# A residual transformer-style block on eight cores: one Strassen partial sum moves from SBUF into the third PSUM bank, and two steps change engine

## The chip, the cores and the metric

The kernel runs on the 8 cores of one Trainium2 chip, each core on its own part of the tokens, with no exchange between them. The metric is device time in microseconds of the slowest core, as a median of runs. In the rows below PE is TensorE's matmul, PEld its weight load, DVE is VectorE, ACT is ScalarE, POOL is GpSimd, SP is SyncE. PSUM is the memory that TensorE writes, 8 banks of 128 x 512 float32; SBUF is the working memory (one tensor here, called arena). GpSimd's instructions here read and write SBUF alone.

## The reference, cut to what matters

For each of 4 x 2048 tokens of width 2048 (each core has 1024 tokens, as two halves of 512):

```python
h = rmsnorm(x, norm1_g)
b_a, c_a, v_a, v_b, g_a, g_b = jnp.split(h @ w_in, splits, axis=-1)
u = causal_depthwise_conv(c_a * v_a, conv_w, conv_b)
y_a = (b_a * u) @ w_a_out
y_b = per_group_linear(multiscale_pool(v_b)) * pool_scale
merged = sigmoid(g_a + gb[:D]) * y_a + sigmoid(g_b + gb[D:]) * y_b
x = x + merged @ w_o
h2 = rmsnorm(x, norm2_g)
x = x + (silu(h2 @ w_ffn_gate) * (h2 @ w_ffn_up)) @ w_ffn_down
return rmsnorm(x, final_g)
```

## The kernel before, in words

Nearly all large matrix products are done by Strassen's scheme with Winograd's sums: a 2 x 2 product of blocks by 7 block products instead of 8. The rest is done plainly. Weights and activations are bfloat16, sums are float32.

The work is a list of units, each with one weight load of 4096 columns: input projections in four kinds ("cv", "vb", "b", "gate"), then "wo" (the projection after the merge), then the feed-forward part, whose 44 hidden blocks are cut into chunks of 4, 8, 8, 8, 8, 8: "ff" units (gate and up products of one hidden block) and "dn" units (down products, added to x). The Strassen units are worked in groups. A group has 7 steps, each one block product: 8 matmuls of 128 x 128 by 512 columns in most units, and 4 matmuls in the 32 groups of the "dn" units (two groups to a unit, four units to a stage, four stages between stretches of "ff" units). There are 106 groups: 10 of cv, vb and b, 16 gate, 8 wo, 40 ff and 32 dn.

A group owns three PSUM banks X, Y, Z; the next group owns the other three (`parity`), so TensorE can go on while the other engines read. With M1, M2, ... for the block products, the steps before the change are: step 0 M1 into X, step 1 M2 into Y, step 2 M3 into Z, step 3 a product onto X, step 4 onto Y, step 5 onto Z, step 6 onto X. After a step other engines read its bank (functions `common`, `residual`, `c11`, `c22` and the loops that call them):

- after step 0 ScalarE copies X (M1) to a buffer tS;
- after step 1 VectorE writes tD = Y - tS (M2 - M1);
- after step 2 VectorE writes tS = Z + tD;
- after step 4 VectorE writes tS = tS - Y;
- after step 5 VectorE adds tD and Z (`c11`) in cv, vb, b, gate and ff groups; after step 6 it adds tS and X (`c22`);
- in the wo and dn groups (`residual`) each of these results is added to x in SBUF at once: from PSUM by VectorE, from tD and tS by GpSimd.

The next step that accumulates onto a bank waits until the reads of that bank are over. `run_group` sets the order: it emits step s of the group and behind it the readers of step s-1; readers of step 6 are carried into the next group behind its step 0 (here "the carried addition": in a dn group x += X, which has to follow GpSimd's addition to the same block of x). Each engine works its instructions strictly in this order:

```python
            def run_group(prods, urg, carry, left=0, extra=None):
                for s in range(7):
                    prods[s]()
                    ...
                    for c in (carry if s == 0 else urg[s - 1]):
                        c()
                    pump(-(-len(queue) // (7 - s + 7 * left)))
```

`pump` puts further VectorE work between: the sums of weights that the next unit needs (five per unit, 128 x 1024 bfloat16, here "weight sums") and sums of activations. In a dn unit the five weight sums stand behind steps 0 to 4 of its first group, and the second group has none. `Emitter.op` derives the waits from what each instruction reads and writes. It also has a rule for PSUM: an instruction that reads a bank waits for readers of that bank on other engines that stand before it:

```python
            if r.psum:
                toks += [t for t in r.r if t[0] is not own]
```

In wo groups ScalarE also squares each finished block of x, and GpSimd adds the squares up (`stat_hooks`): four more GpSimd additions per group, with two buffers tE for the squares.

Of the kernel before, what the change touches and what calls it, by code (L numbers as in the profile page):

```python
# [237 lines left out]
def build_nc():  # L238
# [12 lines left out]
    with ExitStack() as es:  # L251
# [137 lines left out]
        def program():  # L389
# [103 lines left out]
            PSPEC = [(0, "s5", "22", True), (1, "22", "s4", True), (2, "s1", "s1", True), (0, "11", "s3", False),  # L493
# [370 lines left out]
            for n in range(6, 16):  # L864
# [6 lines left out]
                if kind == "cv":  # L871
# [3 lines left out]
                    urg[3].append(lambda X=X, par=par: acopy(tE[par], bank(X), [r_bank[X]], [r_tE[par]]))  # L875
                    urg[5].append(c11(par, Z))
# [6 lines left out]
                elif kind == "b":  # L883
                    j0, j1 = 2 * idx, 2 * idx + 1
                    urg[3].append(lambda X=X, j0=j0: tt(bu[:, j0, 512:1024], bank(X), R3[0][:, 512:1024], ALU.mult,
# [9 lines left out]
                else:  # L895
# [69 lines left out]
            for n in range(16, 32):  # L965
# [6 lines left out]
                urg[3].append(lambda X=X, par=par, j=j: func(tE[par], bank(X), AF.Sigmoid, [r_bank[X], R["prm"]],  # L972
# [235 lines left out]
            for n in range(N0 + NPL, len(UNITS)):  # L1208
# [194 lines left out]
```

How the kernel before makes its waits and increments, by code:

```python
    def wait_tokens(self, engname, toks):  # L183
        if self.cur != engname:
            return
        need = {}
        for (s, v) in toks:
            if need.get(s, 0) < v:
                need[s] = v
        for s, v in need.items():
            if self.waited.get(s, 0) >= v:
                continue
            self.eng.wait_ge(s.h, v)
            self.waited[s] = v
# [13 lines left out]
    def op(self, engname, fn, reads=(), writes=(), sem=None, inc=1):  # L208
        toks = []
        own = self.engsem.get(engname)
        for r in reads:
            toks += r.w
            if r.psum:
                toks += [t for t in r.r if t[0] is not own]
        for w in writes:
            toks += w.w + w.r + w.pr
        if engname == "pe":
            toks = [t for t in toks if t[0] is not own]
        self.wait_tokens(engname, toks)
        ins = fn(self.eng) if self.cur == engname else None
        s = sem if sem is not None else self.engsem[engname]
        s.count += inc
        if ins is not None:
            ins.then_inc(s.h, inc)
        tok = (s, s.count)
        for r in reads:
            r.r.append(tok)
        for w in writes:
            if w.r:
                w.pr = w.r
                w.r = []
                w.w = [tok]
            else:
                w.w.append(tok)
        return tok
```

## Time and profile before

| what | value |
|---|---|
| median of 3 runs | 1492.33 us (1492.06 to 1493.19) |
| span of the profiled execution, slowest core (first to last instruction) | 1491.0 us |
| spans of the eight cores | 1485.5 to 1491.0 us |
| PE busy | 1427.2 us, 96% |
| DVE busy | 1077.1 us, 72% |
| ACT busy | 289.7 us, 19% |
| POOL busy | 275.7 us, 18% |

The profiled execution has a span and no time of its own beside it; the median of the runs is 1.3 us longer than its span, which is what lies before the first and behind the last instruction. Matmuls overlap in the records (each 380 ns long, with a shorter distance from one to the next), so a busy TensorE is not proof of a full one; how long one step really takes is read from the distance of repeated events.

### The profile page before, as it was taken

How to read it: one execution, taken by the hardware profiler on the slowest of the kernel's cores; microseconds unless marked ns; L12 is line 12 of the kernel's file. 1: busy time of each engine (PE TensorE's matmuls, PEld its weight loads, DVE VectorE, ACT ScalarE, POOL GpSimd, SP SyncE). 2: the span in 40 equal slices, each digit the busy share in tenths (PEclk: the TensorE clock that was granted, in tenths of full speed). 3: DMA queues.
4: the chain of work that ended last, by engine and by line, in shares of the span. 5: the costliest groups of instructions: out<-in, count | busy, mean ns of one | idle time of the engine just before them, and what ended most of it. 6: DMA issues, size and time to landing. Idle time of an engine off the chain costs nothing.

```text
span 1491.0 us, 19797 instructions; the slowest of 8 cores (1485.5 to 1491.0 us)
## 1 busy us (share of the span) xinstructions
PE 1427.2 (96%) x6727; PEld 645.6 (43%) x6862; DVE 1077.1 (72%) x1674; ACT 289.7 (19%) x474; POOL 275.7 (18%) x287
## 2 busy tenths in 40 slices
PE   8999999999999999999999999999999999999993
PEld 3444444444444444444444344434443444344441
DVE  4877788666677678476767976797679766976444
ACT  4521111122122223330011011101111111011143
POOL 0200000000000046520000420042004200420075
PEclk9999999999999999999999999999999999999996
DMA  9835426345544495534444444444444444444425
GB/s 235 166 64 91 78 52 103 66 76 85 95 79 83 75 264 116 92 57 85 85 85 85 85 85 85 85 85 86 85 85 85 81 89 86 82 79 91 87 55 201
DMA packets 26162, 143.04 MB, mean 96 GB/s; under 512 B 3024, under 2 KB 3280, under 8 KB 11472
## 3 DMA queue, kind: packets, MB, share of 16 engines
q0 software_dynamic: 17568, 116.40, 44.4%
q1 hardware_dynamic: 8496, 25.37, 5.0%
q8 instruction: 56, 0.92, 0.2%
q14 instruction: 42, 0.34, 0.1%
HBM read 249.77 MB, written 8.39 MB: 173 GB/s over the span
## 4 chain that ended last, share of the span: by engine, by line
PE 85%; DVE 5%; issue 5%; POOL 1%; ACT 1%; DMA 1%; POOLq 0%; DVEq 0%; SPq 0%; ACTq 0%
PE ps L416 72%; PE ps L624 8%; DVE arena L397 4%; PE ps L1274 2%; PE ps L1189 2%; POOL arena L397 1%; PE ps L571 1%; DMA arena<-x_t 1%; ACT arena L407 1%; DVE arena L403 1%; PE ps L595 0%; ACT ps L407 0%; ACT L407 0%; DVEq L193 0%; POOLq L251 0%
## 5 line engine op out<-in xcount | busy, mean ns | idle before, releaser
L416 PE MATMUL ps<-arena 128*128 128x512 bf16 x5250 | 1163.6, 380 | 31.3 <-DVE arena L397 24.0
L416 PEld LDWEIGHTS ps<-arena 128*128 128x128 bf16 x5360 | 521.4, 98 | 670.4 <-issue 57.4
L397 DVE TENSOR_TENSOR arena<-ps,arena 128x512 f32<-128x512 f32 (+2 forms) x660 | 451.2, 699 | 259.6 <-PE ps L416 186.5
L397 DVE TENSOR_TENSOR arena<-arena 128x1024 bf16<-128x1024 bf16 (+6 forms) x721 | 489.3, 710 | 17.6 <-ACT arena L407 7.6
L397 POOL TENSOR_TENSOR arena<-arena 128x512 f32<-128x512 f32 (+1 forms) x161 | 210.0, 1317 | 221.7 <-DVE arena L397 162.4
L437 POOL DMA_DIRECT2D arena<-wpack x105 | 57.0, 543 | 809.9 <-PE ps L416 527.9
L400 ACT COPY arena<-ps 128x512 f32<-128x512 f32 (+1 forms) x134 | 74.1, 560 | 432.1 <-PE ps L416 352.1
L624 PE MATMUL ps<-arena 128*128 128x512 bf16 x624 | 139.8, 379 | 1.7 <-POOL arena L397 0.5
L407 ACT ACTIVATE arena<-arena 128x512 f32<-128x512 f32 (+1 forms) x139 | 85.5, 625 | 243.9 <-DVE arena L397 202.7
L397 DVE TENSOR_TENSOR arena<-arena,ps 128x512 f32<-128x512 f32 x106 | 72.5, 684 | 77.8 <-PE ps L416 77.8
L624 PEld LDWEIGHTS ps<-arena 128*128 128x128 bf16 x640 | 62.3, 98 | 79.9 <-issue 8.1
L407 ACT ACTIVATE arena<-arena,prm 128x512 f32<-128x512 f32 (+2 forms) x94 | 69.8, 754 | 97.0 <-DVE arena L397 85.7
L407 ACT ACTIVATE arena<-ps 128x512 f32<-128x512 f32 x50 | 29.7, 597 | 207.0 <-PE ps L416 185.8
L403 DVE SCALAR_TENSOR_TENSOR arena<-arena,prm,ps 128x512 bf16<-128x512 f32 (+1 forms) x72 | 49.0, 740 | 27.4 <-ACT ps L407 19.2
L1274 PE MATMUL ps<-arena 128*128 128x512 bf16 x251 | 55.2, 379 | 0.3
L407 ACT ACTIVATE arena<-ps,prm 128x512 f32<-128x512 f32 x32 | 22.0, 687 | 160.2 <-PE ps L416 101.1
L446 POOL DMA_DIRECT2D arena<-wpack x16 | 8.5, 530 | 173.9 <-PE ps L416 173.9
L1274 PEld LDWEIGHTS ps<-arena 128*128 128x128 bf16 x256 | 25.1, 98 | 30.5 <-issue 0.6
L571 PE MATMUL ps<-arena,ones 128*128 128x512 f32 (+1 forms) x42 | 23.0, 667 | 8.5 <-DVE arena L397 3.9
L403 DVE SCALAR_TENSOR_TENSOR arena<-arena,prm 128x1024 f32<-128x1024 f32 (+1 forms) x20 | 21.2, 1070 | 10.6 <-ACT arena L407 8.3
L1189 PE MATMUL ps<-arena 128*128 128x512 bf16 x125 | 27.6, 379 | 0.2
L403 DVE SCALAR_TENSOR_TENSOR arena<-ps,prm,arena 128x512 f32<-128x512 f32 x32 | 23.8, 743 | 0.0
(28 smaller groups left out, 104.2 us busy)
## 6 DMA issues: line engine op xcount, KB each, us to landing
arena<-wpack POOLq DMA_DIRECT2D x106, 1024.0 KB, 9.4
arena<-x_t SPq DMA_DIRECT2D x8, 1024.0 KB, 15.0
arena<-x_t SPq DMA_DIRECT2D x16, 512.0 KB, 14.9
out<-arena SPq DMA_DIRECT2D x32, 256.0 KB, 2.9
arena<-wpack POOLq DMA_DIRECT2D x16, 320.0 KB, 4.1
arena<-x_t SPq DMA_DIRECT2D x1, 128.0 KB, 2.6
prm<-sparams SPq DMA_DIRECT2D x1, 64.0 KB, 2.8
pos_sb<-pos SPq DMA_DIRECT2D x1, 8.0 KB, 12.0
```

The lines of the kernel that those rows point to most:

```text
L397: em.op(eng, lambda e: e.tensor_tensor(out=out, in0=a, in1=b, op=op), reads, writes)
L400: em.op("act", lambda e: e.copy(out=out, in_=a), reads, writes)
L403: em.op(eng, lambda e: e.scalar_tensor_tensor(out=out, in0=a, scalar=s, in1=b, op0=op0, op1=op1), reads, writes)
L407: em.op("act", lambda e: e.activation(out=out, in_=a, func=f, **kw), reads, writes)
L416: ins = e.matmul(out, lhs(k), rhs(k), start=(start and k == 0), stop=(k == n - 1), skip_group_check=True)
L437: em.op("pool", lambda e: e.dma_start(out=ba(RAW[rsl(n)], sz), in_=wpack[:, off:off + sz]), writes=list(rawq(n).values()), sem=s_slot[rsl( ...
L446: em.op("pool", lambda e: e.dma_start(out=exb[j % 2], in_=wpack[:, off:off + sz]), writes=[r_ex[j % 2]], sem=s_ex[j % 2], inc=16)
L571: em.op("pe", lambda e: e.matmul(out, ones[:, :], rhs, start=start, stop=stop, skip_group_check=True), [R["ones"]] + reads, writes)
L624: ins = e.matmul(bank(B), q[w + ("1" if k < 8 else "2")][:, k % 8, :], mv(k), start=(k == 0), stop=(k == 15), skip_group_check=True)
L1189: ins = e.matmul(bank(B + h), w[:, e_, k % 2, g, k // 2, :], actv(slots[k // 2], "%d%d" % (k % 2 + 1, h + 1)), start=(k == 0), stop=(k == ...
L1274: ins = e.matmul(bank(B), w[:, k, :], actv(slots[k // 2], op), start=(k == 0), stop=(k == 7), skip_group_check=True)
```

## The change

The order of the block products becomes step 0 M1 into X, step 1 M2 into Y, step 2 a product onto X, step 3 M3 onto Z, and 4 to 6 as before. VectorE writes M2 - M1 into bank Z itself, and steps 3 and 5 accumulate on it. ScalarE copies Z out to tS after step 3. The separate additions tS = Z + tD and `c11` are gone; X is read after step 2 instead of step 3. In `residual` the addition of tD by GpSimd is gone, and the addition of Y to x, VectorE's before, is a ScalarE copy of Y to tD and a GpSimd addition.

```diff
-            PSPEC = [(0, "s5", "22", True), (1, "22", "s4", True), (2, "s1", "s1", True), (0, "11", "s3", False),
+            PSPEC = [(0, "s5", "22", True), (1, "22", "s4", True), (0, "11", "s3", False), (2, "s1", "s1", False),
                      (1, "s2", "11", False), (2, "s7", "s7", False), (0, "s6", "s6", False)]
...
                     0: [lambda: acopy(tS[par], bank(X), [r_bank[X]], [r_tS[par]])],
-                    1: [lambda: tt(tD[par], bank(Y), tS[par], ALU.subtract, [r_bank[Y], r_tS[par]], [r_tD[par]])],
-                    2: [lambda: tt(tS[par], bank(Z), tD[par], ALU.add, [r_bank[Z], r_tD[par]], [r_tS[par]])],
-                    3: [],
+                    1: [lambda: tt(bank(Z), bank(Y), tS[par], ALU.subtract, [r_bank[Y], r_tS[par]], [r_bank[Z]])],
+                    2: [],
+                    3: [lambda: acopy(tS[par], bank(Z), [r_bank[Z]], [r_tS[par]])],
                     4: [lambda: tt(tS[par], tS[par], bank(Y), ALU.subtract, [r_tS[par], r_bank[Y]], [r_tS[par]])],
...
                 urg = common(par, bk)
-                urg[2].append(addx(0, j, tD[par], [r_tD[par]], "pool"))
-                urg[3].append(addx(1, j, bank(X), [r_bank[X]]))
-                urg[4].append(addx(0, j + 8, bank(Y), [r_bank[Y]]))
+                urg[2].append(addx(1, j, bank(X), [r_bank[X]]))
+                urg[4].append(lambda: acopy(tD[par], bank(Y), [r_bank[Y]], [r_tD[par]]))
+                urg[4].append(addx(0, j + 8, tD[par], [r_tD[par]], "pool"))
                 urg[4].append(addx(1, j + 8, tS[par], [r_tS[par]], "pool"))
                 urg[5].append(addx(0, j, bank(Z), [r_bank[Z]]))
                 urg[6].append(addx(1, j + 8, bank(X), [r_bank[X]]))
...
-                    urg[3].append(lambda X=X, par=par: func(tE[par], bank(X), AF.Silu, [r_bank[X]], [r_tE[par]]))
-                    urg[5].append(c11(par, Z))
-                    urg[5].append(lambda par=par: func(tD[par], tD[par], AF.Silu, [r_tD[par]], [r_tD[par]]))
+                    urg[2].append(lambda X=X, par=par: func(tE[par], bank(X), AF.Silu, [r_bank[X]], [r_tE[par]]))
+                    urg[5].append(lambda Z=Z, par=par: func(tD[par], bank(Z), AF.Silu, [r_bank[Z]], [r_tD[par]]))
```

The cv, vb, b and gate loops change as the ff loop does (cv and vb: a ScalarE copy of Z where `c11` stood; b: the multiplication reads Z itself). Per group VectorE has two instructions fewer. Over the program VectorE goes from 1674 to 1462 instructions and ScalarE gains 153 copies (one of Z in each of 106 groups, one of Y in each of 40 wo and dn groups, seven more in cv and vb); TensorE's and GpSimd's counts stay.

First place: VectorE in a dn unit, from the carried addition of the group before to the middle of the unit's first group. In these rows sm1 is ScalarE's count, sm2 VectorE's own, sm3 TensorE's, sm4 GpSimd's, sm65 to sm67 weight loads; the 128x1024 rows are weight sums. Before (the first row ends with the carried addition):

```order
L397 TENSOR_TENSOR arena<-ps,arena 128x512 [waits sm3,sm4] x2
L397 TENSOR_TENSOR arena<-arena 128x1024 [waits sm65]
L397 TENSOR_TENSOR arena<-arena 128x1024
L397 TENSOR_TENSOR arena<-ps,arena 128x512 [waits sm3,sm1]
L397 TENSOR_TENSOR arena<-arena 128x1024
L397 TENSOR_TENSOR arena<-ps,arena 128x512 [waits sm3,sm2]
L397 TENSOR_TENSOR arena<-arena 128x1024
L397 TENSOR_TENSOR arena<-ps,arena 128x512 [waits sm3]
L397 TENSOR_TENSOR arena<-arena 128x1024 [waits sm2]
L397 TENSOR_TENSOR arena<-arena,ps 128x512 [waits sm2,sm3]
```

The same place now:

```order
L397 TENSOR_TENSOR arena<-ps,arena 128x512 [waits sm3,sm4]
L397 TENSOR_TENSOR arena<-arena 128x1024 [waits sm67]
L397 TENSOR_TENSOR arena<-arena 128x1024
L397 TENSOR_TENSOR ps<-ps,arena 128x512 [waits sm3,sm1]
L397 TENSOR_TENSOR arena<-arena 128x1024
L397 TENSOR_TENSOR arena<-ps,arena 128x512 [waits sm3]
L397 TENSOR_TENSOR arena<-arena 128x1024 [waits sm2] x2
L397 TENSOR_TENSOR arena<-arena,ps 128x512 [waits sm1,sm3]
```

The carried addition and two weight sums still stand ahead of the subtraction, which now writes ps; the addition tS = Z + tD is gone, and tS - Y waits for ScalarE (the copy of Z) besides TensorE.

Second place: TensorE in the dn groups, 4 matmuls to a step. Before, from step 6 of one group to step 5 of the next:

```order
L416 MATMUL ps<-arena 128x512 [waits sm2]
L416 MATMUL ps<-arena 128x512 x15
L416 MATMUL ps<-arena 128x512 [waits sm1]
L416 MATMUL ps<-arena 128x512 x3
L416 MATMUL ps<-arena 128x512 [waits sm2]
L416 MATMUL ps<-arena 128x512 x3
L416 MATMUL ps<-arena 128x512 [waits sm2]
L416 MATMUL ps<-arena 128x512 x3
```

Now, from step 2 of one group to step 2 of the next:

```order
L416 MATMUL ps<-arena 128x512 [waits sm1]
L416 MATMUL ps<-arena 128x512 x3
L416 MATMUL ps<-arena 128x512 [waits sm2]
L416 MATMUL ps<-arena 128x512 x7
L416 MATMUL ps<-arena 128x512 [waits sm1]
L416 MATMUL ps<-arena 128x512 x3
L416 MATMUL ps<-arena 128x512 [waits sm2]
L416 MATMUL ps<-arena 128x512 x11
L416 MATMUL ps<-arena 128x512 [waits sm1]
L416 MATMUL ps<-arena 128x512 x3
```

Before, TensorE ran steps 6, 0, 1, 2 (16 matmuls) behind one wait, then waited for ScalarE at step 3 and for VectorE at steps 4, 5 and 6. Now it waits for ScalarE at step 2, for VectorE's write of Z at step 3, for ScalarE's copy of Z at step 5, and for VectorE at step 6.

Third place: GpSimd in one dn unit of two groups, between two weight loads. Before, its four additions waited for VectorE alone:

```order
L437 DMA arena<-wpack 128x4096 [waits sm66,sm3]
L397 TENSOR_TENSOR arena<-arena 128x512 [waits sm2] x4
L437 DMA arena<-wpack 128x4096 [waits sm67,sm3]
L397 TENSOR_TENSOR arena<-arena 128x512 [waits sm2] x4
L437 DMA arena<-wpack 128x4096 [waits sm65,sm3]
```

Now:

```order
L437 DMA arena<-wpack 128x4096 [waits sm66,sm3]
L397 TENSOR_TENSOR arena<-arena 128x512 [waits sm1,sm4]
L397 TENSOR_TENSOR arena<-arena 128x512 [waits sm2]
L397 TENSOR_TENSOR arena<-arena 128x512 [waits sm1,sm4]
L397 TENSOR_TENSOR arena<-arena 128x512 [waits sm2]
L437 DMA arena<-wpack 128x4096 [waits sm67,sm3]
```

In each group the first addition (of Y, through tD) now waits for ScalarE's copy, and the second (of tS, on the block of x that the carried addition also writes) stands directly behind it in GpSimd's order.

## Rows read from the trace of the kernel before

**Rows 1.** The page: busy time of each engine, and the costliest matmul group.
```profile
PE 1427.2 (96%) x6727; PEld 645.6 (43%) x6862; DVE 1077.1 (72%) x1674; ACT 289.7 (19%) x474; POOL 275.7 (18%) x287
...
L416 PE MATMUL ps<-arena 128*128 128x512 bf16 x5250 | 1163.6, 380 | 31.3 <-DVE arena L397 24.0
```
**Rows 2.** Windows: stretch, length, busy PE, PEld, DVE, ACT, POOL, PEclk, DMA, GB/s.
```profile
885.00:957.00 72.00, 71.68 (x329) 32.61 (x334) 49.86 (x88) 10.88 (x18) 3.02 (x6) 1.00 0.48 88
968.20:1022.10 53.90, 49.73 (x221) 21.17 (x225) 50.89 (x79) 4.69 (x8) 23.36 (x20) 1.00 0.43 79
200.00:218.00 18.00, 15.92 (x106) 7.61 (x106) 14.20 (x23) 2.56 (x5) 0.53 (x1) 1.00 0.34 60
258.00:276.00 18.00, 14.41 (x54) 5.81 (x53) 12.03 (x19) 4.69 (x6) 0.53 (x1) 0.81 0.14 23
```
**Rows 3.** Timeline of ScalarE, ff: start us, us, instruction [idle before <-releaser].
```profile
885.44 0.59 ACT L400 COPY arena<-ps 128x512 f32<-128x512 f32 x1 [2.08 <-PE ps L416]
...
897.47 0.59 ACT L400 COPY arena<-ps 128x512 f32<-128x512 f32 x1 [2.02 <-PE ps L416]
...
909.56 0.59 ACT L400 COPY arena<-ps 128x512 f32<-128x512 f32 x1 [2.02 <-PE ps L416]
```
**Rows 4.** Timeline of ScalarE, dn stage: the copy of X in three groups.
```profile
1003.88 0.59 ACT L400 COPY arena<-ps 128x512 f32<-128x512 f32 x1 [6.53 <-PE ps L416]
1009.92 0.59 ACT L400 COPY arena<-ps 128x512 f32<-128x512 f32 x1 [5.46 <-PE ps L416]
1017.04 0.59 ACT L400 COPY arena<-ps 128x512 f32<-128x512 f32 x1 [6.53 <-PE ps L416]
```
**Rows 5.** Timeline, VectorE and GpSimd, end of one dn group, start of the next.
```profile
1007.24 0.69 DVE L397 TENSOR_TENSOR arena<-arena,ps 128x512 f32<-128x512 f32 x1 [0.17 <-PE ps L416]
...
1008.07 1.27 POOL L397 TENSOR_TENSOR arena<-arena 128x512 f32<-128x512 f32 x1 [1.00 <-DVE arena L397]
...
1009.44 0.69 DVE L397 TENSOR_TENSOR arena<-ps,arena 128x512 f32<-128x512 f32 x1 [0.32 <-POOL arena L397]
...
1010.05 1.28 DVE L397 TENSOR_TENSOR arena<-arena 128x1024 bf16<-128x1024 bf16 x2
1011.25 0.68 DVE L397 TENSOR_TENSOR arena<-ps,arena 128x512 f32<-128x512 f32 x1
```
**Rows 6.** Timeline of a cv group, from the carried additions to the subtraction.
```profile
161.29 0.96 PE L595 MATMUL ps<-halo,arena 128*128 128x16 bf16 x32
...
161.63 1.29 DVE L397 TENSOR_TENSOR arena<-ps,arena 128x512 f32<-128x512 f32 x2 [1.10 <-PE ps L416]
...
163.02 0.69 DVE L397 TENSOR_TENSOR arena<-arena 128x512 f32<-128x512 f32 x1
163.81 1.24 ACT L407 ACTIVATE arena<-arena,prm 128x1024 f32<-128x1024 f32 x1 [6.86 <-DVE arena L397]
...
167.76 0.68 DVE L397 TENSOR_TENSOR arena<-ps,arena 128x512 f32<-128x512 f32 x1
```
**Rows 7.** Timeline of a wo group: ScalarE's last square, GpSimd, ScalarE's next copy.
```profile
589.44 0.63 ACT L407 ACTIVATE arena<-arena 128x512 f32<-128x512 f32 x1 [1.04 <-POOL arena L397]
589.88 2.50 POOL L397 TENSOR_TENSOR arena<-arena 128x512 f32<-128x512 f32 x2
589.98 0.57 ACT L400 COPY arena<-ps 128x512 f32<-128x512 f32 x1
```
**Rows 8.** Timeline, first dn group of a stage: the subtraction, the step behind it.
```profile
971.36 0.68 DVE L397 TENSOR_TENSOR arena<-ps,arena 128x512 f32<-128x512 f32 x1
...
972.18 1.02 PE L416 MATMUL ps<-arena 128*128 128x512 bf16 x4 [0.56 <-DVE arena L397]
```
**Rows 9.** Timeline of VectorE in the ff group of the first copy: its subtraction.
```profile
887.96 0.68 DVE L397 TENSOR_TENSOR arena<-ps,arena 128x512 f32<-128x512 f32 x1
```
**Rows 10.** Timeline of PE: two long waits before step 4 (a cv and a gate group).
```profile
209.00 5.34 PE L416 MATMUL ps<-arena 128*128 128x512 bf16 x23 [1.90 <-DVE arena L397]
...
262.49 2.72 PE L416 MATMUL ps<-arena 128*128 128x512 bf16 x6 [3.37 <-DVE arena L397]
```

More of the change, by code:

```diff
@@ L536, in common @@
                 }
-            def c11(par, Z, dst=None, rdst=None):
-                dst, rdst = (tD[par], r_tD[par]) if dst is None else (dst, rdst)
-                return lambda: tt(dst, bank(Z), tD[par], ALU.add, [r_bank[Z], r_tD[par]], [rdst])
             def c22(par, X, dst=None, rdst=None):
@@ L874, in program @@
                     urg[0].append(lambda s=s: halo_cv(6 + s, s))
-                    urg[3].append(lambda X=X, par=par: acopy(tE[par], bank(X), [r_bank[X]], [r_tE[par]]))
-                    urg[5].append(c11(par, Z))
+                    urg[2].append(lambda X=X, par=par: acopy(tE[par], bank(X), [r_bank[X]], [r_tE[par]]))
+                    urg[5].append(lambda Z=Z, par=par: acopy(tD[par], bank(Z), [r_bank[Z]], [r_tD[par]]))
                     urg[6] += [c22(par, X),
@@ L884, in program @@
                     j0, j1 = 2 * idx, 2 * idx + 1
-                    urg[3].append(lambda X=X, j0=j0: tt(bu[:, j0, 512:1024], bank(X), R3[0][:, 512:1024], ALU.mult,
+                    urg[2].append(lambda X=X, j0=j0: tt(bu[:, j0, 512:1024], bank(X), R3[0][:, 512:1024], ALU.mult,
                                                         [r_bank[X], r_R3[0]], [R["bu"]]))
@@ L888, in program @@
                                                         [r_bank[Y], r_R3[1]], [R["bu"]]))
-                    urg[5].append(c11(par, Z))
-                    urg[5].append(lambda par=par, j0=j0: tt(bu[:, j0, 0:512], tD[par], R3[0][:, 0:512], ALU.mult,
-                                                            [r_tD[par], r_R3[0]], [R["bu"]]))
+                    urg[5].append(lambda Z=Z, j0=j0: tt(bu[:, j0, 0:512], bank(Z), R3[0][:, 0:512], ALU.mult,
+                                                        [r_bank[Z], r_R3[0]], [R["bu"]]))
                     urg[6].append(c22(par, X))
@@ L899, in program @@
                                                         [r_V[s]]))
-                    urg[3].append(lambda X=X: acopy(V1[0][:, 528:1040], bank(X), [r_bank[X]], [r_V[0]]))
+                    urg[2].append(lambda X=X: acopy(V1[0][:, 528:1040], bank(X), [r_bank[X]], [r_V[0]]))
                     urg[4].append(lambda Y=Y: acopy(V1[1][:, 16:528], bank(Y), [r_bank[Y]], [r_V[1]]))
-                    urg[5].append(c11(par, Z, V1[0][:, 16:528], r_V[0]))
+                    urg[5].append(lambda Z=Z: acopy(V1[0][:, 16:528], bank(Z), [r_bank[Z]], [r_V[0]]))
                     urg[6].append(c22(par, X, V1[1][:, 528:1040], r_V[1]))
@@ L971, in program @@
                 prep(n + 1)
-                urg[3].append(lambda X=X, par=par, j=j: func(tE[par], bank(X), AF.Sigmoid, [r_bank[X], R["prm"]],
+                urg[2].append(lambda X=X, par=par, j=j: func(tE[par], bank(X), AF.Sigmoid, [r_bank[X], R["prm"]],
                                                              [r_tE[par]], bias=PW(j)))
@@ L975, in program @@
                                                              [r_gB[par]], bias=PW(16 + j)))
-                urg[5].append(c11(par, Z))
-                urg[5].append(lambda par=par, j=j: func(tD[par], tD[par], AF.Sigmoid, [r_tD[par], R["prm"]],
-                                                        [r_tD[par]], bias=PW(j)))
+                urg[5].append(lambda Z=Z, par=par, j=j: func(tD[par], bank(Z), AF.Sigmoid, [r_bank[Z], R["prm"]],
+                                                             [r_tD[par]], bias=PW(j)))
                 urg[6].append(c22(par, X))
@@ L1221, in program @@
                     ra = r_act[slot]
-                    urg[3].append(lambda X=X, par=par: func(tE[par], bank(X), AF.Silu, [r_bank[X]], [r_tE[par]]))
-                    urg[5].append(c11(par, Z))
-                    urg[5].append(lambda par=par: func(tD[par], tD[par], AF.Silu, [r_tD[par]], [r_tD[par]]))
+                    urg[2].append(lambda X=X, par=par: func(tE[par], bank(X), AF.Silu, [r_bank[X]], [r_tE[par]]))
+                    urg[5].append(lambda Z=Z, par=par: func(tD[par], bank(Z), AF.Silu, [r_bank[Z]], [r_tD[par]]))
                     urg[6].append(c22(par, X))
```

## The prediction, made before the changed kernel was run

> **What bounds the kernel now.** I read the page first: TensorE is busy for 1427.2 of 1491.0 us, VectorE for 1077.1, and the large matmul group waited 31.3 us in all, 24.0 of them for VectorE [rows 1]. So at most some 30 us can be won by shorter waits, and the question is where waits arise. The windows split the time: in an ff stretch TensorE is busy for 71.68 of 72 us with VectorE at 49.86, in a dn stage for 49.73 of 53.90 with VectorE at 50.89 [rows 2]. The ff stretch is bound by TensorE alone, the dn stage by VectorE and what it waits for.
>
> The length of a step comes from repeated events. ScalarE's copy of X comes once a group; in ff two copies lie 12.09 us apart (897.47 to 909.56) [rows 3], so a step of 8 matmuls is 12.09 / 7 = 1.727 us, a step of 4 is 0.863, a matmul 0.216. A record is 380 ns long [rows 1]: the next step may begin 0.165 us before the last one's end. In the dn stage the copies come 6.04 and 7.12 us apart [rows 4]: 7 x 0.863 = 6.04 is a dn group without a wait, and the first group of a unit (weight sums between) costs 1.08 more. Sixteen units make 17 us of the 24.0.
>
> **The change part by part.** VectorE loses two instructions of about 0.6 us per group (weight sums and subtraction start 0.60 apart in [rows 5]), 212 in all, some 127 us. Where TensorE is the bound this is worth nothing; it pays only in waits. ScalarE gains 153 copies of 0.59 us, 90 us on an engine busy for 289.7. The products are the same. What costs is the new order of waits: the subtraction had two steps between itself and the step that needs it (1 and 4), now one (1 and 3); the same holds for reading X (0 and 2) and Z (3 and 5).
>
> *The dn groups.* With only 0.863 us per step, there is a loop from one group's tS - Y to the next one's. ScalarE's copy of Y reads the bank that tS - Y reads, so it waits for VectorE; GpSimd then makes two additions in a row; the carried addition needs the second; and behind the carried addition in VectorE's order stands the next group's subtraction, which step 3 now needs. Summed: tS - Y 0.69 [rows 5]; to ScalarE 0.10 (163.02 + 0.69 to 163.81 in [rows 6]); copy 0.59 [rows 4]; to GpSimd 0.14 (1007.93 to 1008.07) [rows 5]; two additions in a row 2.50 [rows 7]; to VectorE 0.10 (1009.34 to 1009.44) and carried addition, 0.60 to the next start [rows 5]; subtraction 0.68 and to TensorE 0.14 (971.36 + 0.68 to 972.18) [rows 8]; steps 3 and 4, 7 x 0.216 + 0.38 = 1.89; to tS - Y about 0.11. That is 7.54 us, where 7.12 were measured from the first to the second group of a unit. From a second group to the next first group two weight sums stand ahead of the subtraction (1010.05 to 1011.25, 1.20) [rows 5], and the five starts between it and tS - Y take 3.0 where 2.82 are free, 0.18: 8.92, where 6.04 were measured. Per stage 4 x 0.42 + 3 x 2.88 = 10.3. Going in, the subtraction that released step 4 in [rows 8] now releases step 3, one step earlier: +0.86. Going out, step 5 waits for the copy of Z: about 0.2 + 0.59 + 0.14 behind step 3 instead of 0.70, +0.23. Four stages: 4 x 11.4 = **45.6 us**. The loop holds a few hand-overs of 0.1 that I take from other pairs; 0.15 either way in each of 32 groups is +-5.
>
> *ff.* In every second group the queued sums hold the subtraction up: it ends at 888.64 [rows 9], +0.14 gives 888.78. Step 0 ended some 0.15 before its copy at 885.44 [rows 3], so step 3 could begin at 885.29 + 2 x 1.727 - 0.165 = 888.58. The wait is 0.20, hidden before because step 4 was meant. Sixteen groups, and 0.8 in the first of all: **+4.0**.
>
> *cv to gate.* In [rows 6] step 6 ends just before 161.63; the halo product (some 0.8 of its 0.96) and three steps of 1.727 bring step 3 to about 167.3. The subtraction, behind three carried operations and two convolution steps that wait for ScalarE, ends at 168.44: wait 1.3. Four groups look so: +5.2. In the first vb group TensorE waited at step 4 already; now one step more lies behind the same subtraction, +1.7. In the cv group of [rows 10] the wait was 1.90, and VectorE, busy without a break, comes 1.3 earlier: +0.2. Gate 0 waited 3.37; 1.3 earlier, one step more, and its later wait for Z + tD gone: -0.5. The rest +0.6. Sum **+7.2**.
>
> *wo.* Steps of 1.727 cover the loop, but GpSimd also adds squares. From the start of tS - Y: 1.52 to its first addition, four of 1.25 [rows 7] to 6.5, then the last square (0.08 + 0.63), for it needs the buffer that the fourth frees, and behind it on ScalarE the next copy of X, which starts 0.54 behind the square [rows 7] and ends at 7.7. Step 2 needs that copy at 7.7 + 0.14, and could start at 6.6 (four steps behind step 4, less 0.28). Wait 1.2 in each of six groups, **+7.4**. One GpSimd addition more or less ahead is 1.25 a group: 0 to +15.
>
> *VectorE writing PSUM.* No row shows it. VectorE's operations take 0.68 to 0.69 with PSUM among the inputs [rows 5, 9] and 0.69 without [rows 6], so where operands lie does not show; I take 0.68, with 0.1 either way on about 58 subtractions that TensorE waits for: +-6.
>
> The Trainium skill, "Perfetto Trace Analysis", section "Optimizing Scalar/DVE Operations", gives VectorE about 125 ns of access overhead on PSUM and 60 on SBUF. By that figure, an estimate from the page alone, 58 x 0.065 = 3.8 us would come on top, 1560; no run here shows it.
>
> Sum: 45.6 + 4.0 + 7.2 + 7.4 = 64.2 us. The profiled execution spans 1491.0, the median is 1.3 longer and carries the same work, so **1492.3 + 64.2 = about 1557 us**, 4.3% slower.
>
> **The rivals.**
>
> *Faster: VectorE is the limit of the dn stage, and is relieved.* 50.89 of 53.90 us speak for it [rows 2], as do the 24.0 us of waits for VectorE. If only its queue counts, these waits go: 1468. Against it, VectorE would wait in the loop above for GpSimd. It turns at a loop below 6.04 us: the two GpSimd additions would have to take 1.0 us together, not 2.50. The skill's same section has the rule behind this rival: when VectorE is saturated, moving work to ScalarE may help (and moving it to GpSimd may not). By that rule alone 1468; the trace agrees that VectorE is nearly full in dn.
>
> *The loop is shorter.* If the carried addition does not hold the subtraction up, only single waits are left in dn: 0.23 at step 2 (copy of X), 0.08 at step 3, 0.23 at step 5, 0.54 x 32 = 17 us, and the 17 us of old waits go. With the other 18.6: 1511. For it: GpSimd's additions would have to end 1.5 us earlier than I sum.
>
> *The clock falls.* In a first dn group TensorE would stand still for some 2.4 us before step 3. A stretch with a wait of 1.90 kept the granted clock at 1.00, one with 3.37 had 0.81 over 18 us, that is 3.4 us at full clock lost, part of it at 1.2 GHz instead of 2.4 [rows 2, 10]. 2.4 lies between, nearer to the first. If all twelve such waits brought it about, 41 us more: 1598.
>
> *It does not matter.* All new waits lie in slack: 1492. The 12.09 us of a full ff group against 7.54 of loop speak for that outside dn.
>
> **How the numbers follow.** Chances: forecast 0.72, shorter loop 0.12, clock 0.08, faster 0.05, nothing 0.03. A measurement of this kernel tells 0.2% (3 us) from no change. Forecast's bounds: 5 + 6 + 7 us on either side, not all one way, give 1540 to 1574; toward the clock (a third of the twelve) to 1582, and a little below. Range **1538 to 1582**. Faster 0.05, same 0.03, slower 0.92.
>
> **What would show it.** In the changed profile the copies of X in the dn stage come in turns of about 7.5 and 8.9 us; a dn stage takes 65 us instead of 53.9; two GpSimd additions of 1.25 stand back to back, and VectorE's idle time ahead of the carried addition is released by GpSimd; TensorE waits for ScalarE in dn (0.2 at a time) and in wo (about 1.2); ff stretches keep TensorE above 98%; VectorE has 1462 instructions; the subtraction with ps as output takes 0.68. I am wrong if VectorE goes on without a gap ahead of the subtraction in dn, if GpSimd's two additions are not on the chain that ended last, or if the waits sit outside dn.

## The result and the profile after

The changed kernel takes 1569.7 us in the median, the kernel before 1492.2 beside it: a ratio of 1.0515 (95% interval 1.0497 to 1.0532), 5.2% slower. Forecast were 1557, between 1538 and 1582. In some executions the cores of one half of the chip are slower; the medians given here count such executions and the ratios leave them out, which makes the largest difference in experiment 9 (1472.0 us with them, 1471.2 without). The profiled execution spans 1567.6 us on its slowest core against 1491.0, so the traces have 76.6 us to account for.

The page, lines that answer to [rows 1]:

```profile
PE 1456.5 (93%) x6862; PEld 641.1 (41%) x6862; DVE 931.2 (59%) x1462; ACT 376.3 (24%) x627; POOL 267.9 (17%) x287
...
L416 PE MATMUL ps<-arena 128*128 128x512 bf16 x5360 | 1192.0, 382 | 79.2 <-DVE ps L397 66.2
...
L397 DVE TENSOR_TENSOR arena<-arena,ps 128x512 f32<-128x512 f32 x106 | 72.8, 687 | 177.3 <-PE ps L416 177.3
...
L397 DVE TENSOR_TENSOR ps<-ps,arena 128x512 f32<-128x512 f32 x106 | 73.6, 694 | 41.3 <-PE ps L416 35.0
```

VectorE has lost 146 us of work, from 72% to 59% of the span, and the large matmul group waits 79.2 us instead of 31.3. The releaser of most of it is a form that did not exist before: VectorE writing ps, the subtraction. The subtraction itself costs nothing extra: 694 ns when it writes PSUM, 687 for the same kinds of inputs written to SBUF. So it comes late; it is not slow. The waits of TensorE by releaser (total, times, longest):

```profile
PE ps L416 <- DVE ps L397: 66.2, 41, 3.6
PE ps L416 <- ACT arena L400: 9.0, 8, 1.5
```

**The dn stage.** One turn from a unit's second group to the next unit's first, from the timeline of the changed kernel (start, us, instruction):

```profile
1010.47 6.50 PE L416 MATMUL ps<-arena 128*128 128x512 bf16 x28 [1.31 <-DVE ps L397]
...
1018.22 6.55 PE L416 MATMUL ps<-arena 128*128 128x512 bf16 x28 [1.26 <-DVE ps L397]
...
1020.28 0.69 DVE L397 TENSOR_TENSOR arena<-arena,ps 128x512 f32<-128x512 f32 x1 [1.62 <-PE ps L416]
1021.06 0.59 ACT L400 COPY arena<-ps 128x512 f32<-128x512 f32 x1 [1.08 <-DVE arena L397]
...
1021.85 2.50 POOL L397 TENSOR_TENSOR arena<-arena 128x512 f32<-128x512 f32 x2 [5.18 <-ACT arena L400]
...
1024.45 0.69 DVE L397 TENSOR_TENSOR arena<-ps,arena 128x512 f32<-128x512 f32 x1 [2.50 <-POOL arena L397]
1025.06 1.28 DVE L397 TENSOR_TENSOR arena<-arena 128x1024 bf16<-128x1024 bf16 x2
1026.26 0.69 DVE L397 TENSOR_TENSOR ps<-ps,arena 128x512 f32<-128x512 f32 x1
...
1027.10 3.14 PE L416 MATMUL ps<-arena 128*128 128x512 bf16 x13 [2.33 <-DVE ps L397]
...
1029.25 0.69 DVE L397 TENSOR_TENSOR arena<-arena,ps 128x512 f32<-128x512 f32 x1
```

Read it down: tS - Y at 1020.28, ScalarE's copy of Y behind it (released by VectorE), two GpSimd additions in a row, the carried addition (VectorE stood idle for 2.50 us before it, released by GpSimd), two weight sums, the subtraction, step 3, and 8.97 us after the first the next tS - Y. (The view ends at 1030, hence only 13 matmuls in the row of 1027.10.) That is the loop of the forecast, turn by turn. Step 3 starts at 1010.47, 1018.22 and 1027.10: 7.75 and 8.88 us, forecast 7.54 and 8.92.

What the dn stages cost shows in the copy of X of the last ff group ahead of a stage and of the first ff group behind it. Before (timeline of ScalarE):

```profile
957.90 0.59 ACT L400 COPY arena<-ps 128x512 f32<-128x512 f32 x1 [2.02 <-PE ps L416]
...
1023.95 0.59 ACT L400 COPY arena<-ps 128x512 f32<-128x512 f32 x1 [6.32 <-DVE arena L397]
```

and the changed kernel, first and second stage, with one ff group more at 935.12:

```profile
829.96 0.59 ACT L400 COPY arena<-ps 128x512 f32<-128x512 f32 x1 [2.85 <-PE ps L416]
...
910.80 0.59 ACT L400 COPY arena<-ps 128x512 f32<-128x512 f32 x1 [2.23 <-PE ps L416]
...
935.12 0.59 ACT L400 COPY arena<-ps 128x512 f32<-128x512 f32 x1 [2.85 <-PE ps L416]
...
995.97 0.59 ACT L400 COPY arena<-ps 128x512 f32<-128x512 f32 x1 [2.85 <-PE ps L416]
...
1073.78 0.59 ACT L400 COPY arena<-ps 128x512 f32<-128x512 f32 x1 [2.23 <-PE ps L416]
```

The second stage went from 66.05 to 77.81 us, +11.76; the first one (66.05 before, 80.84 now) +14.79; the other two, read in the same way, +13.07 and +12.27: 51.9 us. Two groups of ff, 910.80 to 935.12, take 24.32 us where 885.44 to 909.56 in [rows 3] was 24.12.

**The clock.** Windows of the changed kernel, columns as in [rows 2]: a whole ff stretch, the first vb group, what followed a wait of 2.26 us in dn that ended at 860.97, and the wait of the timeline above (2.33, to 1027.10) with what followed it:

```profile
905.00:977.00 72.00, 71.71 (x330) 31.93 (x331) 41.37 (x72) 14.21 (x24) 5.63 (x8) 1.00 0.48 88
128.00:146.00 18.00, 14.53 (x55) 5.86 (x54) 11.17 (x15) 2.93 (x5) 0.53 (x1) 0.81 0.55 94
861.70:865.10 3.40, 3.40 (x10) 1.22 (x9) 2.20 (x4) 0.92 (x2) 0.00 (x0) 0.50 0.98 202
1026.00:1031.00 5.00, 3.89 (x18) 1.68 (x19) 4.63 (x8) 1.17 (x2) 0.17 (x1) 1.00 0.91 184
```

Behind the first of these waits the granted clock was 0.50, that is 1.2 GHz, for 3.4 us; behind the second it stayed at 1.00, 2.4 GHz. On this core it fell four times in the dn stages, three of them in the first stage, which lost 3.0 us more than the second, and once in the third, which lost 1.3 more: 4.3 us of the 51.9.

**cv to wo.** Four of TensorE's waits, in the first vb group, in a cv group, in the gate group of [rows 10] and in a wo group (their sums follow below):

```profile
132.03 18.18 PE L416 MATMUL ps<-arena 128*128 128x512 bf16 x69 [3.47 <-DVE ps L397]
...
174.36 7.07 PE L416 MATMUL ps<-arena 128*128 128x512 bf16 x32 [1.05 <-DVE ps L397]
...
274.17 10.05 PE L416 MATMUL ps<-arena 128*128 128x512 bf16 x38 [3.60 <-DVE ps L397]
...
594.37 12.25 PE L416 MATMUL ps<-arena 128*128 128x512 bf16 x56 [1.45 <-ACT arena L400]
```

ScalarE and GpSimd ahead of the one in wo:

```profile
587.62 5.41 POOL L397 TENSOR_TENSOR arena<-arena 128x512 f32<-128x512 f32 x4 [5.26 <-ACT arena L400]
...
593.12 0.63 ACT L407 ACTIVATE arena<-arena 128x512 f32<-128x512 f32 x1 [1.04 <-POOL arena L397]
593.66 0.57 ACT L400 COPY arena<-ps 128x512 f32<-128x512 f32 x1
```

In wo it is the forecast's order: four GpSimd additions, the last square, the copy of X, and TensorE 0.14 behind its end. The four took 5.41 us, not 5.0.

### The profile page after: what moved, and what is told of

Read it like the earlier page. It is cut to its first block, busy times and chain, and to the rows that moved or that the text cites. A ratio compares the mean times of both kernels' runs of the same rounds, so it can differ in the third digit from the quotient of the medians.

```text
span 1567.6 us, 19943 instructions; the slowest of 8 cores (1559.2 to 1567.6 us)
## 1 busy us (share of the span) xinstructions
PE 1456.5 (93%) x6862; PEld 641.1 (41%) x6862; DVE 931.2 (59%) x1462; ACT 376.3 (24%) x627; POOL 267.9 (17%) x287
## 4 chain that ended last, share of the span: by engine, by line
PE 78%; DVE 6%; issue 6%; POOL 3%; DMA 3%; ACT 2%; POOLq 0%; DVEq 0%; SPq 0%; ACTq 0%
PE ps L416 66%; PE ps L620 7%; DVE arena L397 4%; POOL arena L397 3%; DMA arena<-x_t 3%; PE ps L1267 2%; DVE ps L397 2%; PE ps L1183 2%; ACT arena L407 1%; PE ps L567 1%; DVE arena L403 1%; ACT arena L400 1%; ACT ps L407 0%; PE ps L591 0%; DVEq L193 0%
## 5 line engine op out<-in xcount | busy, mean ns | idle before, releaser
L416 PE MATMUL ps<-arena 128*128 128x512 bf16 x5360 | 1192.0, 382 | 79.2 <-DVE ps L397 66.2
L397 DVE TENSOR_TENSOR arena<-arena 128x1024 bf16<-128x1024 bf16 (+8 forms) x718 | 464.2, 689 | 15.1 <-ACT arena L407 7.8
L397 DVE TENSOR_TENSOR arena<-ps,arena 128x512 f32<-128x512 f32 (+2 forms) x345 | 241.2, 713 | 330.7 <-PE ps L416 180.4
L400 ACT COPY arena<-ps 128x512 f32<-128x512 f32 (+1 forms) x287 | 163.8, 574 | 624.6 <-PE ps L416 481.7
L397 POOL TENSOR_TENSOR arena<-arena 128x512 f32<-128x512 f32 (+1 forms) x161 | 203.4, 1283 | 300.9 <-ACT arena L400 161.4
L620 PE MATMUL ps<-arena 128*128 128x512 bf16 x640 | 140.9, 379 | 1.1 <-ACT arena L407 0.6
L407 ACT ACTIVATE arena<-ps 128x512 f32<-128x512 f32 x90 | 53.7, 597 | 247.9 <-PE ps L416 226.8
L397 DVE TENSOR_TENSOR ps<-ps,arena 128x512 f32<-128x512 f32 x106 | 73.6, 694 | 41.3 <-PE ps L416 35.0
L407 ACT ACTIVATE arena<-arena,prm 128x512 f32<-128x512 f32 (+2 forms) x78 | 58.2, 761 | 68.6 <-DVE arena L397 48.8
L407 ACT ACTIVATE arena<-arena 128x512 f32<-128x512 f32 (+1 forms) x99 | 60.1, 623 | 58.4 <-POOL arena L397 31.6
L407 ACT ACTIVATE arena<-ps,prm 128x512 f32<-128x512 f32 x48 | 33.0, 687 | 135.6 <-PE ps L416 79.2
L1267 PE MATMUL ps<-arena 128*128 128x512 bf16 x256 | 55.6, 379 | 0.0
L1183 PE MATMUL ps<-arena 128*128 128x512 bf16 x128 | 27.8, 379 | 0.0
## 6 DMA issues: line engine op xcount, KB each, us to landing
arena<-x_t SPq DMA_DIRECT2D x8, 1024.0 KB, 14.5
```

What stands on the lines that cost most here:

```text
L397: em.op(eng, lambda e: e.tensor_tensor(out=out, in0=a, in1=b, op=op), reads, writes)
L400: em.op("act", lambda e: e.copy(out=out, in_=a), reads, writes)
L407: em.op("act", lambda e: e.activation(out=out, in_=a, func=f, **kw), reads, writes)
L416: ins = e.matmul(out, lhs(k), rhs(k), start=(start and k == 0), stop=(k == n - 1), skip_group_check=True)
L620: ins = e.matmul(bank(B), q[w + ("1" if k < 8 else "2")][:, k % 8, :], mv(k), start=(k == 0), stop=(k == 15), skip_group_check=True)
L1183: ins = e.matmul(bank(B + h), w[:, e_, k % 2, g, k // 2, :], actv(slots[k // 2], "%d%d" % (k % 2 + 1, h + 1)), start=(k == 0), stop=(k == ...
```

## The experiments

The theory is the **loop**: GpSimd's second addition, and whatever VectorE has queued between the carried addition and the subtraction, sit in a loop longer than the 6.04 us of a dn group. Rivals: **single waits** (every part of the change adds its own short wait, no loop), the **PSUM write**, and **VectorE's amount of work**. Ratios are against runs of the kernel before on the same chip.

**1. GpSimd's two additions swapped in the changed kernel.**

```diff
-                urg[4].append(addx(0, j + 8, tD[par], [r_tD[par]], "pool"))
                 urg[4].append(addx(1, j + 8, tS[par], [r_tS[par]], "pool"))
+                urg[4].append(addx(0, j + 8, tD[par], [r_tD[par]], "pool"))
```

> The changed kernel with GpSimd's two additions behind step 4 of wo and dn groups in the other order: tS first (the block of x that the carried addition also writes), the copied Y second. Loop theory (ScalarE copy and two GpSimd additions hold the carried addition, it holds the subtraction): the carried addition is released 1.25 + 0.69 us earlier; first to second group 6.5 us, second to first about 7.5 (weight sums now beside the second GpSimd addition, so slower), a unit 14.0 instead of 16.6: 16 x 2.6 = 42 us less, about 1528; wo stays as it is. Single-wait theory (only the shorter distance between a read and the step that needs it counts): nothing changes, 1565 to 1572. Theory that writing PSUM by VectorE or accumulating on it is slow in itself: nothing changes either.

Measured: 1525.4 us, ratio 1.0244 (1.0167 to 1.0322). Two lines in another order give back 44 us; the loop theory had 1528. Timeline, end of a first group in dn:

```profile
1013.14 2.49 POOL L397 TENSOR_TENSOR arena<-arena 128x512 f32<-128x512 f32 x2 [4.39 <-DVE arena L397]
...
1014.50 0.69 DVE L397 TENSOR_TENSOR arena<-ps,arena 128x512 f32<-128x512 f32 x1 [0.64 <-POOL arena L397]
...
1015.83 0.70 DVE L397 TENSOR_TENSOR ps<-ps,arena 128x512 f32<-128x512 f32 x1 [0.64 <-PE ps L416]
```

The carried addition starts while GpSimd is still at its second addition, and ahead of the subtraction VectorE now waits for TensorE: the loop is open here.

**2. Y added by VectorE as before, the rest of the change kept.**

```diff
-                urg[4].append(lambda: acopy(tD[par], bank(Y), [r_bank[Y]], [r_tD[par]]))
-                urg[4].append(addx(0, j + 8, tD[par], [r_tD[par]], "pool"))
+                urg[4].append(addx(0, j + 8, bank(Y), [r_bank[Y]]))
```

> The changed kernel, but Y is added to x by VectorE as before (no copy of Y, one GpSimd addition per group); the rest of the change stays. Loop theory: as in the run with the swapped order, and no second GpSimd addition beside the weight sums: a dn unit about 13.4, 52 us less, and in wo GpSimd has one addition less, so step 2 no longer waits for the copy of X, 8 us less: about 1508. Single-wait theory: a VectorE instruction more per group, so no gain: 1565 to 1575. PSUM-write theory: no gain.

Measured: 1513.1 and 1516.5 us, the two of four runs that count, too few for a ratio. With Y back on VectorE, 53 to 57 us return. As the cause of the loss, single waits and the PSUM write (106 writes to PSUM are still there) fall. The time is 5 to 8 us over the 1508 that the loop theory had, and the excess is in wo: of the seven waits for ScalarE there one is left (1.17 us), but six waits for the subtraction, of 0.37 to 1.03 us, stand in the place of the others:

```profile
577.45 12.25 PE L416 MATMUL ps<-arena 128*128 128x512 bf16 x56 [1.03 <-DVE ps L397]
```

**3. The kernel before with the Y part alone** (copy of Y by ScalarE, GpSimd adds tD, then Y, then tS).

```diff
-                urg[4].append(addx(0, j + 8, bank(Y), [r_bank[Y]]))
+                urg[4].append(lambda: acopy(tD[par], bank(Y), [r_bank[Y]], [r_tD[par]]))
+                urg[4].append(addx(0, j + 8, tD[par], [r_tD[par]], "pool"))
```

> The kernel before with only the second part of the change: Y of wo and dn groups is copied by ScalarE and added to x by GpSimd; order of products, tD and tS as before. Loop theory: the same loop with step 4 instead of step 3 behind the subtraction, 0.86 shorter: second to first group 7.9, first to second 6.7, a unit 14.6 against 13.2 before: about 23 us slower, 1515. Single-wait theory: all distances are as before and VectorE has an instruction less per group, so not slower: 1480 to 1493. PSUM-write theory: 1492 or less.

Measured: 1553.0 us, ratio 1.0444 (1.0333 to 1.0555). The sign was the loop's; the size was missed by 38 us. A unit's first group shows why:

```profile
1028.04 0.68 DVE L397 TENSOR_TENSOR arena<-ps,arena 128x512 f32<-128x512 f32 x1
1028.64 0.68 DVE L397 TENSOR_TENSOR arena<-arena 128x1024 bf16<-128x1024 bf16 x1
...
1028.88 1.56 POOL L397 TENSOR_TENSOR arena<-arena 128x512 f32<-128x512 f32 x1 [2.25 <-DVE arena L397]
1029.24 0.68 DVE L397 TENSOR_TENSOR arena<-ps,arena 128x512 f32<-128x512 f32 x1
1029.84 1.16 DVE L397 TENSOR_TENSOR arena<-arena 128x1024 bf16<-128x1024 bf16 x1
...
1030.92 0.68 DVE L397 TENSOR_TENSOR arena<-ps,arena 128x512 f32<-128x512 f32 x1
1031.52 0.68 DVE L397 TENSOR_TENSOR arena<-arena 128x1024 bf16<-128x1024 bf16 x1
1032.12 0.67 DVE L397 TENSOR_TENSOR arena<-arena,ps 128x512 f32<-128x512 f32 x1
```

From the subtraction to tS - Y takes 4.08 us with VectorE never idle. I had put TensorE's steps between the two, some 2 us; five VectorE operations stand there, three of them weight sums. What stands in VectorE's order belongs to the loop on both sides of the subtraction. The second part of the change alone thus makes a loss of 61 us on the kernel before; with the first part 77.

**4. The changed kernel with the dn groups of before** (order of products and `residual` chosen by kind of unit).

```diff
-                for (bi, wn, bn, st) in PSPEC:
+                for (bi, wn, bn, st) in (PSPEC0 if UNITS[n][0] == "dn" else PSPEC):
...
-                    urg = residual(par, bk, j)
+                    urg = residual0(par, bk, j)
```

> The changed kernel with the 32 dn groups as before the change (order of products, residual additions); cv to gate, wo and ff as changed. By the steps of the trace the dn groups hold 51 of the 77 us: 1518. Every theory that puts the loss into the dn groups expects this; one that puts it into longer VectorE or ScalarE instructions everywhere, or into lost TensorE clock all along, would leave over 1540.

Measured: 1519.9 us, ratio 1.0177 (1.0146 to 1.0208). The dn groups hold 1569.7 - 1519.9 = 49.8 us of the loss, the rest of the program 27.7.

**5. The kernel before with the weight sums of a dn unit moved** (`at=(2, 4, 5)` in the dn call).

```diff
-                    pump(-(-len(queue) // (7 - s + 7 * left)))
+                    if at is None:
+                        pump(-(-len(queue) // (7 - s + 7 * left)))
+                    elif s in at:
+                        pump(-(-len(queue) // (len(at) - at.index(s) + len(at) * left)))
```

> The kernel before, with only the place of the five weight sums of a dn unit changed: they stand behind steps 2, 4 and 5 of the unit's first group and behind steps 2 and 4 of the second, so none stands between the carried addition and the subtraction. If VectorE's order around the carried addition makes the old waits (one group in two 7.12 us, the other 6.04), both groups come to 6.1 to 6.4 us, a unit loses some 0.7 us of its 13.16, and sixteen units some 11: 1481, between 1476 and 1485. If VectorE is simply full in dn (50.89 of 53.90 us), where its sums stand makes no difference: 1490 to 1494.

Measured: 1480.6 us, ratio 0.9925 (0.9912 to 0.9938): as expected of VectorE's order. The old dn waits, too, came mostly from where sums stood, not from how much VectorE had to do.

**6. The same move in the changed kernel** (`at=(2, 5, 6)`).

> The changed kernel, with the five weight sums of a dn unit behind steps 2, 5 and 6 of the first group (one each) and behind steps 2 and 5 of the second. The loop theory: no sum stands between the carried addition and the subtraction any more, so a first group costs what a second did, 7.6 to 7.8 us instead of 8.88, sixteen times 1.1 to 1.3, some 19 us; and with the 2.4 us waits gone the granted clock stays at 1.00 in dn, 4 to 6 us more: about 1546, between 1540 and 1552. If instead VectorE's amount of work or the PSUM write makes the dn loss, the place of the sums changes nothing: 1565 to 1573.

Measured: 1552.0 us, ratio 1.0400 (1.0385 to 1.0414), at the edge of what was expected. Timeline of three groups in dn:

```profile
1018.15 6.55 PE L416 MATMUL ps<-arena 128*128 128x512 bf16 x28 [1.30 <-DVE ps L397]
...
1021.79 2.94 POOL L397 TENSOR_TENSOR arena<-arena 128x512 f32<-128x512 f32 x2 [4.68 <-ACT arena L400]
1022.02 1.58 DVE L397 TENSOR_TENSOR arena<-arena 128x1024 bf16<-128x1024 bf16 x1
...
1026.27 6.55 PE L416 MATMUL ps<-arena 128*128 128x512 bf16 x28 [1.57 <-DVE ps L397]
...
1029.90 2.49 POOL L397 TENSOR_TENSOR arena<-arena 128x512 f32<-128x512 f32 x2 [5.17 <-ACT arena L400]
...
1033.94 0.38 PE L416 MATMUL ps<-arena 128*128 128x512 bf16 x1 [1.12 <-DVE ps L397]
```

The long turn of 8.88 us is gone: 8.12 and 7.67. The 0.45 between them is the pair of GpSimd additions, 2.94 us beside a weight sum (itself 1.58 instead of 0.68) and 2.49 without one; 16 x 0.45 = 7 us is about what 1546 missed.

**7. The kernel before, Y by ScalarE and GpSimd, but tS first** (experiment 3 with the order of experiment 1).

> The kernel before with only the addition of Y handed to ScalarE's copy and GpSimd, but with GpSimd's addition of tS ahead of it, so that the carried addition waits for one GpSimd addition as before. The loop theory: the loop is as long as before, VectorE has one operation less but it lay in the wait for GpSimd: 1492, between 1487 and 1500 (the Y addition can reach into the next group's first GpSimd addition). The theory that any work moved from VectorE through ScalarE to GpSimd costs in dn: 1530 to 1552, as with the other order. The theory that VectorE is full and is relieved: 1476 to 1484.

Measured: 1501.9 us, ratio 1.0065 (1.0049 to 1.0081). Against experiment 3 the order alone is worth 51 us. It is 2 us over the range given, and the excess is in wo: TensorE has eleven waits there of 0.20 to 1.11 us, 7.1 us in all, where the kernel before has none.

**8. Experiments 5 and 7 together.**

> The kernel before with the addition of Y by ScalarE's copy and GpSimd, behind GpSimd's addition of tS, and the five weight sums behind steps 2, 4 and 5 of the first group and 2 and 4 of the second. If with the sums out of the loop only VectorE's amount of work is left (11.4 us of operations in a unit of two groups before, 10.2 now, where TensorE needs 12.08), the dn waits vanish: 1475, and 3 to 8 us below the kernel whose sums alone are spread. If the loop through GpSimd is what is left, the same as that kernel, within 3 us.

Measured: 1478.6 us, ratio 0.9907 (0.9893 to 0.9921). 2 us below experiment 5, not 3 to 8: by the number alone that is the other branch, the loop. The trace decides against it: in the dn stages TensorE's records show no wait at all, and in wo ten of 5.9 us in all, which hide the gain.

**9. Experiment 8, but in wo VectorE adds Y.**

```diff
+                if not dn:
+                    urg[4].append(addx(0, j + 8, bank(Y), [r_bank[Y]]))
                 urg[4].append(addx(1, j + 8, tS[par], [r_tS[par]], "pool"))
+                if dn:
+                    urg[4].append(lambda: acopy(tD[par], bank(Y), [r_bank[Y]], [r_tD[par]]))
+                    urg[4].append(addx(0, j + 8, tD[par], [r_tD[par]], "pool"))
```

> The kernel before with the sums of weights spread (behind steps 2, 4 and 5 of a dn unit's first group, 2 and 4 of the second) and, in the dn groups alone, the addition of Y by ScalarE's copy and GpSimd, behind GpSimd's addition of tS; the wo groups are those of before. The kernel with both in wo too took 1478.6 and lost some 6 to 8 us in wo by the waits that its trace shows there at steps 3, 4 and 5. If those come from the addition of Y in wo, this one takes 1472 (1470 to 1474). If they come from something else, 1478.

Measured: 1472.0 us, ratio 0.9858 (0.9844 to 0.9873), the best of all, 1.4% below the kernel before. TensorE in wo, without the waits of experiment 7 (timeline from 560 to 600):

```profile
559.82 40.39 PE L416 MATMUL ps<-arena 128*128 128x512 bf16 x185
```

and a window inside the dn stage:

```profile
965.00:1010.00 45.00, 45.00 (x210) 20.23 (x209) 39.66 (x66) 8.21 (x14) 32.74 (x25) 1.00 0.53 94
```

TensorE is busy for all 45.00 us (210 matmuls, 0.214 each), VectorE for 39.66; in [rows 2] it was 49.73 of 53.90 and 50.89.

**10. The changed kernel with both remedies** (experiments 1 and 6).

> The changed kernel with both remedies: GpSimd adds tS ahead of Y, and the weight sums of a dn unit stand behind steps 2, 5 and 6 of the first group and 2 and 5 of the second. The loop is then tS - Y 0.69, 0.14, one GpSimd addition 1.27, 0.10, carried addition 0.60, subtraction and hand-over 0.82, steps 3 and 4 1.89, 0.11: 5.6 us, under the 6.04 of a group. The loop theory: only the short single waits at steps 2, 3 and 5 are left in dn, 12 to 17 us of waits in all instead of 30 with the order of the additions alone: 1509, between 1505 and 1514, still above the kernel before by what cv to gate, ff and wo lose. If the PSUM write or ScalarE's copies limit dn by themselves, it stays at 1525.

Measured: 1509.7 us, ratio 1.0120 (1.0103 to 1.0137). In dn TensorE's records show no gap, and VectorE waits for TensorE ahead of tS - Y:

```profile
987.86 46.89 PE L416 MATMUL ps<-arena 128*128 128x512 bf16 x200
...
1004.12 0.69 DVE L397 TENSOR_TENSOR arena<-arena,ps 128x512 f32<-128x512 f32 x1 [1.02 <-PE ps L416]
...
1010.66 0.69 DVE L397 TENSOR_TENSOR arena<-arena,ps 128x512 f32<-128x512 f32 x1 [1.02 <-PE ps L416]
```

But 200 matmuls in 46.89 us are 0.234 us each, not 0.216, and from one tS - Y to the next a group takes 6.54 us, not 6.04. So 0.5 us of waits per group are left, 16 us over the 32 groups. They are the short waits ahead of steps 2, 3 and 5, which the prediction put at 0.54 in all: the starts of single matmuls lie 0.15 to 0.18 us further apart there, and the overlap of the records (0.165) covers that up.

Two orders in the code thus gave back 60 us, some 2 of them in wo. That is more than the 50 to 52 that the change cost in dn, because the weight sums made waits in the kernel before too (12 us, experiment 5): the second dn stage, measured as above, takes 64.9 us here and 66.05 in the kernel before. What keeps this kernel 17 us above 1492 is cv to gate, ff and wo, and the short waits of dn are what it could still win there.

## Why the prediction was right, and where its sizes were off

**dn, forecast 45.6: measured 51.9 in the trace, 49.8 by experiment 4.** The step, the loop, is confirmed from both sides: shortening it where GpSimd stands (1), where VectorE stands (6), or at both (10) gave 44, 18 and 60 us (part of it in wo, and part in waits that the kernel before had too), and putting the Y part of it alone into the kernel before cost 61 (3). Where the clock did not fall, a stage costs 11.8 where 11.4 were summed: the hand-over to GpSimd was 0.20, not 0.14, and step 3 to tS - Y in a second group 2.06 (1018.22 to 1020.28), not 2.00. Another 4.3 us are the clock, and the last stage lost 0.5 more than the second.

**ff, 4.0:** 0.20 per two groups where it was measured, as summed, and the stretch of 72 us still has TensorE busy for 71.71.

**cv to gate, 7.2:** the waits came as worked out: four groups of cv and vb at 1.03 to 1.05 us of idle time before step 3, to which the 0.165 is added by which a record ends late (1.2; forecast 1.3), vb 3.47 (it was 1.75 before), the cv group of [rows 10] 2.10 instead of 1.90. Gate 0 is 3.60 where 3.37 stood; I had expected 0.5 less, so that its 0.23 is a loss. With the forecast's 0.6 for the rest that is 4 x 1.2 + 1.7 + 0.2 + 0.2 + 0.6 = 7.5. After the other terms some 10 of the 76.6 us are left for this part. What is over could be the clock, which was granted at 0.81 in the first vb group, where I had reckoned with 1.00; that was not measured by itself.

**wo, 7.4: mis-sized.** Eight waits from 0.71 to 1.51 us add up to 9.8 in the trace, and with 0.165 each to 11.1. In most groups the wait costs 1.6, not 1.2: GpSimd's four additions took 5.41, not 5.0. The wait for ScalarE came in seven groups, not in six; the eighth wait (1.09) is for the subtraction. That the Y addition in GpSimd's order makes the waits for ScalarE, experiment 2 shows: without it one of seven is left. But with the waits for the subtraction that then appear, wo still waits for 5.3 us of its 9.8, so about half of this term comes from the rest of the change and not from the Y addition. On the kernel before, whose order leaves two steps, taking the Y addition out of wo gave back all of it, some 7 us (experiments 8 and 9).

**VectorE writing PSUM:** taken at 0.68, measured 0.694. The Trainium skill, "Perfetto Trace Analysis", section "Optimizing Scalar/DVE Operations", has some 65 ns more overhead for VectorE on PSUM than on SBUF. In the changed kernel VectorE's 128x512 operations on two float32 inputs take 687 ns with all operands in SBUF (77 of them, bfloat16 out), 689 with one input in PSUM and 694 with the output there as well; no such difference shows, and the measurement decides.

**The rival of the clock** was partly true: after the waits of 2.3 us or so the clock fell on this core in four of twelve cases. That this is the third by which the range was stretched is luck. Each fall cost 1.0 to 1.3 us, not 3.4: the wait behind it was shorter in two of the four (0.51 and 0.81 us in the first stage, where 1.15 to 1.20 stood without a fall), so there the loop took part of it up. Why it fell after one wait and not after the other is not settled: with waits of 2.25 to 2.26 us in the first stage, two cores had three falls and two had none.

**The faster rival** was wrong for this change: relieved of 146 us, VectorE stood waiting for GpSimd. But its mechanism was real. With the loop short, the same relief in dn is worth some 9 us (1480.6 to 1472.0, experiments 5 and 9). The rule of the Trainium skill, "Perfetto Trace Analysis", section "Optimizing Scalar/DVE Operations", that offloading from a saturated VectorE may make sense, holds in the one order and costs 61 us in the other (experiment 3).

**The rival of the shorter loop** had the price of what lies under the loop right: 0.54 us of single waits per dn group, against 0.50 in experiment 10, where the loop is open. The 17 us of old waits in dn are not all part of the 24.0 us of [rows 1], as I had it: the 24.0 is idle time behind the ends of records, of which dn has 14.5, and the rest of the 17 lies under the overlap of records.

**One of my own tests misled.** I had said I would be wrong if GpSimd's two additions were not on the chain that ended last. In the dn stages that view has the pair in three turns of 28 and a single addition in one more; in the turn shown above it has none:

```profile
1023.75 1.04 PE ps L416 x4
...
1024.86 0.20 issue
1025.06 0.74 DVE arena L397 x2
```

It goes from the weight sums back to TensorE's step 2 and books 0.20 us of "issue". But the timeline has VectorE at the carried addition from 1024.45 until then, the addition that waited 2.50 us for GpSimd. In this view the addition is missing between the two. By the letter of my test the loop would have failed in most turns; the timeline showed it and experiment 1 settled it.

## What to carry to other kernels

Before moving an operation to an idle engine, follow its result until it comes back to the engine that it left: the count of operations matters less than whether a loop from one group to the next grows beyond the group's time on TensorE. In such a loop every instruction queued in order counts, also those that have nothing to do with it; move those out (weight sums here, 12 us in the kernel before and 18 in the changed one) and put the addition that is waited for first (44 to 51 us). Then, with slack, the relief itself can pay, and only in the stage that needs it. And a TensorE that is busy without a gap can still be waiting a little in every group: compare the distance of repeated events with the time of a group that waits for nothing.

## What was not expected of the hardware

GpSimd's additions and VectorE's weight sums slow each other: 2.94 us for two additions beside a sum and 2.49 without, the sum 1.58 instead of 0.68 (experiment 6). The Trainium skill, "SBUF — State Buffer", section "Who interferes with whom", says that a VectorE instruction with two SBUF inputs contends with a GpSimd instruction that reads SBUF; these rows agree. In experiment 3 the GpSimd addition at 1028.88 took 1.56 us and the weight sum beside it 1.16, while the VectorE operation with one input in PSUM, at 1029.24, kept its 0.68.

In the dn stages of the changed kernel TensorE waits for 1.2 us and for 2.3 us in turn. The granted clock fell to 0.50, that is 1.2 GHz, for some 3.4 us after some of the waits of 2.3 us, and not after others as long. The kernels whose waits in dn were short (experiments 1 and 10) had it at 1.00 in dn windows.
